# Merge columns in the sparse attention: one whole column behind every second unit in place of half a column behind each

## The edit

Before, TensorE computes half a merge column ahead of the first unit and half a column behind each of units 0 to 14. After, it computes a whole column ahead of the first unit and a whole one behind each odd unit from 1 to 13. ScalarE drains the first column ahead of the units and the others at units 2, 4, ... 14, where it did so at units 1, 3, ... 15. VectorE makes its low parts at units 0, 2, ... 14, where it did so at units 1, 3, ... 15.

```diff
@@ TensorE
-            def half_column(bank, part, T, xh, xl, stride):
-
-                nonlocal H
-                if part == 0:
-                    weights(H)
-                for k in range(4 * part, 4 * part + 4):
-                    at_k = slice(k * stride, k * stride + T)
-                    last = three(bank[:, 0:T], half_hi(H, k * P, (k + 1) * P), half_lo(H, k * P, (k + 1) * P),
-                                 xh[:, at_k], xl[:, at_k], k == 0, k == KC - 1)
-                if part:
-                    last.then_inc(half_done, 1)
-                    H += 1
@@ TensorE
                 def merge_column(u):
-                    if u < 2 * KC - 1:
-                        half_column(bankA[(a - 1) % 2] if u % 2 == 0 else bank_a(), 1 - u % 2, S, uh2, ul2, S)
-                half_column(bank_a(), 0, S, uh2, ul2, S)
+
+                    if u % 2 and u < 2 * KC - 1:
+                        project(1, S, uh2, ul2, S)
+                project(1, S, uh2, ul2, S)
                 softmax_units(specs, merge_column, (b2["mbr"], 4 * (lay + 1)))
@@ ScalarE
                 def beside(u):
-                    if u < 16 and u % 2:
+                    if 2 <= u < 16 and u % 2 == 0:
                         merge_raw(16 + u // 2)
                     if 2 <= u < 6:
                         branch_high(1, b2["mbr"], u - 2)
+                merge_raw(16)
                 softmax_units(specs, 1, 1.0, lambda h, bank: f(tile(olat, h), bank[:, 0:S], ACT.Copy), beside)
@@ VectorE
                 def beside(u):
-                    if u % 2:
+                    if u % 2 == 0:
                         lows(1)
                     if 6 <= u < 10:
                         branch_low(1, u - 6)
```

## The program it belongs to

```python
def hybrid_layer(x, w_in, ..., w_branch, w_out, norm_w, cos, sin):
    h = rms_norm(x, norm_w)
    p = h @ w_in
    (dsa_q, dsa_ckv, dsa_krope, idx_q, idx_k, idx_w, dsa_z,
     sb_q, sb_k, sb_v, sb_z,
     ml_qk, ml_v, ml_i, ml_f, ml_o, ml_z, merge) = jnp.split(p, splits, axis=-1)
    y_a = dsa_attention(...)
    y_b = stick_breaking_attention(...)
    h_c = mlstm_chunkwise(...)
    y_c = head_layer_norm(h_c, ml_norm_w) * jax.nn.sigmoid(ml_o.astype(jnp.float32))
    branches = jnp.stack([y_a * jax.nn.silu(dsa_z), y_b * jax.nn.silu(sb_z),
                          y_c * jax.nn.silu(ml_z)], axis=2)
    proj = jnp.einsum('bsgc,gcd->bsgd', branches, w_branch)
    gates = jax.nn.sigmoid(merge.reshape(bsz, seq, N_BRANCHES, D_MODEL).astype(jnp.float32))
    mixed = jnp.sum(gates * proj, axis=2)
    return x + (mixed @ w_out).astype(x.dtype)

# in dsa_attention, per block of 128 queries (8 heads, mask of the selected keys)
        logits = jnp.einsum('bthf,btkf->bthk', qb, kv_sel)
        logits = jnp.where(valid[:, :, None, :], logits, -jnp.inf)
        p = jax.nn.softmax(logits, axis=-1)
        return jnp.einsum('bthk,btkr->bthr', p, kv_sel[..., :DSA_KV_RANK])
```

## The kernel as it stood

| | us |
|---|---|
| median of three runs | 2585.63 |
| lowest, highest | 2581.3, 2585.86 |
| the profiled execution's own time | 2583.04 |
| its span in the profile | 2581.2 |
| TensorE busy | 2444.8 (95%) |
| VectorE busy | 1597.9 (62%) |
| ScalarE busy | 1057.4 (41%) |

### Its profile

How to read it: one execution, slowest core, us unless ns; L and a number is a source line. 1 busy time by engine, 2 the same in 40 slices (tenths; PEclk the granted TensorE clock), 3 DMA queues, 4 the chain that set the end, 5 groups by cost and what they waited for, 6 DMA issues and landing times.

```text
span 2581.2 us, 34916 instructions
## 1 busy us (share of the span) xinstructions
PE 2444.8 (95%) x14062; PEld 2072.4 (80%) x14062; DVE 1597.9 (62%) x2791; ACT 1057.4 (41%) x1783; POOL 0.2 (0%) x4
## 2 busy tenths in 40 slices
PE   6999998997889999989999988899999999999998
PEld 5888886885668888868888865799998988899987
DVE  8777766248567776387523365555675866766757
ACT  3222324226642223242222254544545555455563
POOL 0000000000000000000000000000000000000000
PEclk9999999999999999999999988999999999999999
DMA  6555541220015554214522221255443533444422
GB/s 272 196 196 196 196 163 66 98 82 1 33 70 196 196 196 181 97 69 192 196 98 90 91 83 47 88 180 185 159 172 114 181 118 128 157 146 150 148 108 86
DMA packets 48832, 349.70 MB, mean 135 GB/s; under 512 B 5408, under 2 KB 5536, under 8 KB 6816
## 3 DMA queue, kind: packets, MB, share of 16 engines
q1 hardware_dynamic: 48672, 347.48, 36.7%
HBM read 346.41 MB, written 1.05 MB: 135 GB/s over the span
## 4 chain that ended last, share of the span: by engine, by line
PE 88%; DVE 7%; ACT 3%; issue 2%; DMA 1%; SPq 0%; DVEq 0%; ACTq 0%
PE ps L422 25%; PE ps L423 24%; PE ps L424 24%; PE ps L538 2%; PE ps L618 1%; PE ps L665 1%; PE ps L620 1%; PE ps L619 1%; DVE small L1656 1%; DVE w_lo L1494 1%; PE ps L652 1%; ACT w_hi L1026 1%; PE ps L772 1%; DVE uT L1520 1%; PE ps L632 1%
## 5 line engine op out<-in xcount | busy, mean ns | idle before, releaser
L1026 ACT ACTIVATE w_hi<-ring 128x1024 fp32r<-128x1024 f32 x504 | 533.4, 1060 | 1228.3 <-PE ps L424 1158.2
L1494 DVE TENSOR_TENSOR w_lo<-ring,w_hi 128x1024 fp32r<-128x1024 f32 x504 | 615.9, 1223 | 606.8 <-ACT w_hi L1026 604.0
L422 PE MATMUL ps<-u_hi,w_hi 128*128 128x512 f32 (+1 forms) x1744 | 638.0, 366 | 30.2 <-DVE u_lo L1509 27.8
L423 PE MATMUL ps<-u_lo,w_hi 128*128 128x512 f32 (+1 forms) x1744 | 633.2, 363 | 0.0
L424 PE MATMUL ps<-u_hi,w_lo 128*128 128x512 f32 (+1 forms) x1744 | 630.6, 362 | 0.0
L422 PEld LDWEIGHTS ps<-u_hi,w_hi 128*128 128x128 f32 x1744 | 330.6, 190 | 90.2 <-issue 33.9
L424 PEld LDWEIGHTS ps<-u_hi,w_lo 128*128 128x128 f32 x1744 | 330.6, 190 | 54.7
L423 PEld LDWEIGHTS ps<-u_lo,w_hi 128*128 128x128 f32 x1744 | 330.8, 190 | 50.1 <-issue 0.5
L1482 DVE CUSTOM_DVE_ANT_0 waste<-ring,condb,cols 128x1024 f32<-128x1024 f32 x280 | 346.5, 1278 | 8.3 <-DMA ring<-in_wk 8.3
L422 PE MATMUL ps<-uh,w_hi 128*128 128x256 f32 x1184 | 340.4, 287 | 10.1 <-DVE ul L1793 5.6
L424 PE MATMUL ps<-uh,w_lo 128*128 128x256 f32 x1184 | 329.6, 278 | 0.0
(11 more groups left out here) (297 smaller groups left out, 2654.2 us busy)
## 6 DMA issues: line engine op xcount, KB each, us to landing
ring<-in_wk SPq DMA_DIRECT2D x324, 1024.0 KB, 4.8
hT<-in_x SPq DMA_DIRECT2D x1, 2048.0 KB, 17.7
htabs<-in_htabs SPq DMA_DIRECT2D x1, 1152.0 KB, 7.3
condb<-in_crow SPq DMA_DIRECT2D x1, 1024.0 KB, 5.4
out_t<-uT SPq DMA_DIRECT2D x2, 512.0 KB, 2.7
trig<-in_trig SPq DMA_DIRECT2D x3, 256.0 KB, 5.2
wuk<-in_uk SPq DMA_DIRECT2D x2, 256.0 KB, 5.3
wuv<-in_uv SPq DMA_DIRECT2D x2, 256.0 KB, 6.2
```

The source lines that it names most:

```text
L422: mm(bank, hi, x_hi, start=first, stop=False)
L423: mm(bank, hi, x_lo, start=False, stop=False)
L1026: f(half_hi(K, 0, HALF), ringed(n, K % 2 * HALF, (K % 2 + 1) * HALF), ACT.Copy).then_inc(whi_ready, 1)
L1494: tt(half_lo(K, 0, HALF), ringed(HALF_SLOT[K], K % 2 * HALF, (K % 2 + 1) * HALF), half_hi(K, 0, HALF).bitcast(F32), ALU.subtract).then_inc ...
```

## Expected

TensorE was taken to limit the softmax stage. Seven pairs at 1.1 us, 7.7 us a layer, add 15.4 us for both layers, with 1 us of saved switches and start and end cancelling; forecast 2601 us, range 2593 to 2608.

## Measured

Slower: a run takes 0.64% more time than it did.

The change made the kernel slower: 2600.28 us, the median of six runs (2596.04 to 2604.65), beside 2584.12 us for the kernel before (2580.44 to 2585.86), a ratio of 1.0064 with a 95% interval of 1.0048 to 1.0080.

What follows compares the result with a forecast made beforehand.

Steps and rivals of the forecast that it cites:

- saved switches between attention and column: Sparse attention's softmax stage: one switch from attention to column less per pair saves under 0.1 us each, 1 us in all.
- TensorE limits the stage, and no arithmetic is removed: Sparse attention's softmax stage, about 49 us in each of two layers: TensorE busy 47.9 of 50 us; column work only moves.
- A pair of units and a column grows from 5.81 to 6.9 us: Softmax stage, per pair: 3.5 us to the odd unit's turn, 0.6 turn and product, 2.8 column; 6.9 us, before 5.81.
- The odd unit's turn waits for the chain of `w_hi`, then `w_lo`, maximum and scaling on VectorE: After a column's end, ScalarE's w_hi, then VectorE's w_lo, maximum and scaling delay the odd unit's turn: 3.5 us, formerly 0.27 wait.
- A gain at the start of the stage and a loss at its end cancel: Softmax stage's ends: the column ahead fills TensorE idle time, the last unit meets the chain alone; taken to cancel, unsized.
- The way to the other side: Softmax stage: whole 2.9 us columns let ScalarE and VectorE run ahead, covering the gap; 2583 us. No separate chance given.

## Looking back

### Why the forecast of a slower kernel was right, and which step of it was not

The forecast was 2601 us in a range of 2593 to 2608, 15.4 us more than the 2585.63 known then. The kernel took 2600.28 us, 16.2 more than its 2584.12 before. The forecast also had 1 us of saved switches between attention and column; with it taken off, its own sum is 2600.0 and not 2601.

- **The main cause.** ScalarE and VectorE take their instructions in the order of the program. The change moved the preparation of the next weights (a copy to `w_hi` of 1.06 us and the copy of the finished column on ScalarE, a subtraction to `w_lo` of 1.23 us on VectorE) to the even units, so that on ScalarE it stands between a column's end and the exponential of the next odd unit, and took away the half column that TensorE used to compute meanwhile. In one pair the exponential was possible at 2111.5 us, ScalarE stood idle until the column ended at 2113.6, and the exponential started at 2115.33, behind the preparation. With whole columns on TensorE alone, and the weight preparation left at the odd units, the kernel took 2581.28 us beside 2581.78 for the kernel before; with ScalarE's preparation moved as well it took 2598.55 us, 17.3 us more. That one move on ScalarE is the loss; moving VectorE's as well, as the change does, adds nothing beyond it that the intervals show (1.0066 of the kernel before without it, 1.0064 with it).

- **TensorE limits the stage, and no arithmetic is removed.** Right. It was busy 96% of the stage before, and the number of matmuls stayed at 14062; in the steady part it is now busy 89%.

- **A pair of units and a column grows from 5.81 to 6.9 us.** Right in size, by luck, as the next step shows. The odd units' turns stand 41.59 us apart over six pairs (2110.28 to 2151.87), 6.93 us each: 6.95 for the pairs with the branch's high parts on ScalarE, 7.1 for those with its low parts on VectorE, 6.75 for the others. From the column's end to the turn it is 3.6 us where 3.5 were forecast.

- **The odd unit's turn waits for the chain of `w_hi`, then `w_lo`, maximum and scaling on VectorE.** This step was wrong. The forecast read the chain from unit 14 of the kernel before, where no scores are left to compute. In the middle of the stage the next scores stand ahead of the turn in TensorE's program, and they wait for the exponential on ScalarE: 0.87 us in the pair whose column ends at 2113.6, 4.0 us in six waits of a layer. From the column's end to these scores it is 2.37 us there, and 1.34 with TensorE's columns moved alone. They take 1.26 us from their start to the turn, and in that time VectorE catches up: its scaling ends at 2116.97 and the turn begins at 2117.23. Only in the two of the six pairs where VectorE also makes a low part for the branch is it last, and the turn waits another 0.37 us for it. The two chains end within some tenths of a microsecond of each other, which is why the size came out right from the wrong one. With VectorE's low parts put back to the odd units, and all else as changed, the kernel still took 2598.55 us, and the pairs 6.75 us; had the step been right it would have come back to 2585 to 2588 us.

- **A gain at the start of the stage and a loss at its end cancel, so that seven pairs at 1.1 us, 7.7 us a layer, are all.** Near in size, but nothing cancelled: the stage grew by 8.0 us in the first layer and 8.1 in the second. Of the 8.0, six pairs make 6.6; the last pair and the end make 1.0 (from the turn of unit 13 to the end of the stage 7.98 us, and 6.96 before); and the start lost 0.3 us where a gain had been expected. The last turn waits 2.3 us for VectorE, with nothing left for TensorE beside it.

- **The way to the other side, that a whole column lets ScalarE and VectorE run ahead and cover the gap, ending at 2583 us.** It did not happen in the kernel as changed: ScalarE stood idle for 2.66 us of the column, held by the wait for its end. It is what happened with the weight preparation at the odd units: 2581.28 us, beside 2581.78 for the kernel before. The saved switch from attention to column was worth nothing that can be seen there either; pairs took 5.82 us, as before.

### What to carry to other kernels

When filler work for one engine is moved, look at where the instructions that serve it stand in the programs of the other engines: an instruction that waits for the end of a long piece of filler holds back everything behind it, ready or not. Put such an instruction behind the steps that the limiting engine needs next. Where two engines each have such an instruction and one waits for the other, moving one alone can cost more than moving both: here the two together cost 16 us, the one on ScalarE alone 17, and the one on VectorE alone 63, in part through a lower clock of TensorE.

### What the runs showed of the hardware

TensorE's granted clock fell behind some of these waits. With VectorE's preparation alone at the even units, TensorE was busy 4.33 of 6.8 us in a stretch with two waits (0.27 and 2.19 us), and the granted clock behind it was 0.50 for 2.7 us. This came back in pair after pair: the mean over 2127.8 to 2180 us was 0.87. In the kernel as changed, with waits of 0.6 to 0.9 us in a pair of 6.9 us, it stayed at 1.00 through the whole steady part, and fell to 0.57 only behind the end of the stage, in 2160 to 2164 us, where TensorE had been busy 2.44 of 5.0 us; its matmuls lay 0.21 us apart there, and the way from the end of the first stage to the squares ahead of the second grew from 292.7 to 294.1 us. The second layer had the same wait of 2.3 us at its end and did not show it: 1.00 in the four microseconds behind its stage. Why the two layers differ is not shown. The Trainium skill (TensorE: Matmul & The Clock Gate, section What's actually happening) states two levels, half and full; the 0.50 of one stretch and the 1.00 of the others agree, and 0.57 is the mean over a stretch with both.
